# The first modulation columns by halves, and a down product in two parts around the last turn

### What does this kernel compute?

```python
mod = silu(c) @ w_ada[l] + b_ada[l]           # 9 vectors of 1024 a layer: shift, scale, gate x3
h   = rmsnorm(x, g) * (1 + scale) + shift     # first block, before each stage
y   = (silu(h @ wg) * (h @ wu)) @ wd          # feed-forward stage, both blocks
x   = x + gate * y                            # first block (the half is in the stage's factor)
h   = layer_norm(ALPHA * h + 0.5 * y)         # second block, behind each stage
```

### What does the change do?

It has two parts that are independent of each other.

At the start, a unit of `w_ada` is now a row block of half the columns of both shift and scale. The first 8 units give columns 0 to 511 of both, so half of the tokens' features can be modulated after them. VectorE adds up units 0 to 11, and TensorE multiplies units 12 to 15 by `silu(c)` itself. The weights' first chunks are requested when given units have landed, and the order of the first four is changed (first halves of two pairs, then the second halves). TensorE does the three products that need only the first half before the second half's sums. Six matmuls on `vpad` whose results are not used are gone.

At the end of a stage of the second block (`f >= 4`), the last but one down product of tile 1 is cut into its two row blocks, and the turn of the last hidden tile is put between them; the rounded last tile goes to buffers of its own (`late_hi`, `late_lo`) in every stage.

```diff
 # SyncE and GpSimd queues
+                if c == 0:
+                    for u, (start, half) in ((2, (0, 0)), (7, (256, 0)), (10, (0, 1)), (11, (256, 1))):
+                        slot, turn = landing(0, u)
+                        sp.wait_ge(ada_landed[slot], turn * 16)
+                        load_gu(wg, wu, start, half)
+                    load(rows_of(wd, 0), 2)
...
-                ada_unit(u // KT, u % KT, landing(0, u)[0])
+                slot, half, k = landing(0, u)[0], u // KT, u % KT
+                both = a["w_ada"][0].rearrange("(k p) n -> p k n", p=P)[:, k, 0:2 * D].rearrange("p (m n) -> p m n", m=2)
+                pool.dma_start(ada_raw[slot].rearrange("p (m n) -> p m n", m=2), both[:, :, 512 * half:512 * half + 512])\
+                    .then_inc(ada_landed[slot], 16)
 # TensorE, start
+            pe.wait_ge(c_ready, 1)
             first_sums(0)
             turn_x(0, 0, xn)
-            pe.wait_ge(ada_used, KT + 4)
-            for _ in range(6):
-                pe.matmul(ps[:, 3, :], ident[:], flat(vpad)[:, 0:512], start=True, stop=True)
-            first_sums(1)
+            turn_x(0, 1, xn)
+            first_unit(12)
             ffn(0, 0, xn, xn, 1)
...
+                if f == 0:
+                    s0 = take()
+                    x_ready(0, 0, 0)
+                    gate_up(s0, 0, 0)
+                    first_unit(13)
+                    x_ready(0, 1, 0)
+                    used(gate_up(s0, 0, 1))
+                    first_unit(14)
+                    first_unit(15)
+                    first_sums(1)
+                    s2 = take()
+                    gate_up(s2, 0, 0, EARLY)
+                    s1 = take(1)
+                    x_ready(0, 0, 1)
+                    gate_up(s1, 1, 0).then_inc(gu_ready, 1)
+                    x_ready(0, 1, 1)
+                    gate_up(s1, 1, 1).then_inc(chunk_used, 1)
+                    s3 = take(2)
+                    gate_up(s3, 1, 0, EARLY).then_inc(gu_ready, 1)
...
+            def first_unit(u):
+                slot, turn = landing(0, u)
+                k = u % KT
+                pe.wait_ge(ada_landed[slot], turn * 16)
...
+                for m in range(2):
+                    for t in range(4):
+                        col = KT * m + 4 + t
+                        at_ = 512 * m + t * P
+                        last = pe.matmul(ps[:, 3, col:col + 1], ada_raw[slot][:, at_:at_ + P], c_act[:, k:k + 1],
+                                         start=(u == ADA_BY_DVE and m == 0 and t == 0), stop=False, skip_group_check=True)
 # TensorE, end of a stage
-                used(down(*rows_in(sd), 1))
+                norm_behind = f >= 4 and not last
+                if f < 4:
+                    used(down(*rows_in(sd), 1))
+                else:
+                    down_of(sd, 0, 1)
                 made(n, 1)
                 turn_hid((1,))
-                norm_behind = f >= 4 and not last
+                if f >= 4:
+                    used(down_of(sd, 1, 1))
...
-                down(*dw, 1, final=True, between=(lambda: turn_x(c + 1, 0, src_next)) if norm_behind else None)\
+                late = [late_hi[:, k, :] for k in range(2)], [late_lo[:, k, :] for k in range(2)]
+                to_model(*dw, *late, 1, False, True, (lambda: turn_x(c + 1, 0, src_next)) if norm_behind else None)\
                     .then_inc(acc_ready, 1)
 # VectorE, start
-            for u in range(2 * KT):
-                ada_unit(0, u)
...
+            first_steps(range(KT))
             ahead(1)
-            x_lo_a(0, 0)
+            first_cols(0)
+            first_steps((8, 9))
+            x_lo_a(0, 0, (0,))
+            x_lo_a(0, 1, (0,))
+            first_steps((10, 11))
             ahead(2)
+            first_cols(1)
+            ahead(3)
+            x_lo_a(0, 0, (1,))
+            x_lo_a(0, 1, (1,))
```

More of the change, by code:

```diff
@@ L89, in block_kernel @@
         hid_lo = sb("hid_lo", [P, TT, 2, P], F32R)
+        late_hi = sb("late_hi", [P, 2, P], F32R)
+        late_lo = sb("late_lo", [P, 2, P], F32R)
         ident = sb("ident", [P, P])
@@ L265, in block_kernel @@
         cols_summed = sem("cols_summed")
+        first_half_mod = sem("first_half_mod")
         ada_reduced = sem("ada_reduced")
@@ L513, in at_half, with x_at, freed @@
             return 4 * c + (2 * t + half + 1)
+        def x_at(c, t, half):
+            return 2 * half + t + 1 if c == 0 else at_half(c, t, half)
+        ADA_BY_DVE = 12
+        def freed(n):
+            return 3 if n == 1 else n + 1
         def acc_count(c, t, b):
@@ L559, in slot_free @@
                 if wait and at.n >= RAW_RING:
-                    sp.wait_ge(chunk_used, at.n - RAW_RING + 1)
+                    sp.wait_ge(chunk_used, freed(at.n - RAW_RING))
                 return at.raw_slot()
@@ L590, in rows_of, with ffn_start @@
                 return w.rearrange("(f k p) n -> p f k n", p=P, k=2)[:, i, :, :]
-            def ffn_start(wg, wu, late=False):
-                if late:
-                    sp.wait_ge(ada_used, 10)
+            def ffn_start(wg, wu):
                 load_gu(wg, wu, 0, 0)
-                if late:
-                    sp.wait_ge(ada_used, 16)
                 load_gu(wg, wu, 0, 1)
@@ L605, in pair @@
                     load(rows_of(wd, i), 2)
-                for i in range(PAIRS - 2):
+                if c == 0:
[4 more added lines that the diff above has]
+                    load(rows_of(wd, 0), 2)
+                for i in range(1 if c == 0 else 0, PAIRS - 2):
                     pair(i)
@@ L668, in _, with ffn_a @@
                 sp.dma_start(xt[:, t, :], a["x"][0, t * P:(t + 1) * P, :]).then_inc(x_in, 16)
-            def ffn_a(l, i, c, late=False):
-                ffn_start(a["ffn_wg"][l, i], a["ffn_wu"][l, i], late)
+            def ffn_a(l, i, c):
+                if c:
+                    ffn_start(a["ffn_wg"][l, i], a["ffn_wu"][l, i])
                 ffn_rest(a["ffn_wg"][l, i], a["ffn_wu"][l, i], a["ffn_wd"][l, i], c)
-            ffn_a(0, 0, 0, True)
+            ffn_a(0, 0, 0)
             mix_a0()
@@ L990, in x_ready @@
             def x_ready(c, t, half):
-                pe.wait_ge(x_lo_ready, at_half(c, t, half))
+                pe.wait_ge(x_lo_ready, x_at(c, t, half))
             def turn_x(c, t, src):
@@ L1038, in down, with down_of @@
                                 t, first, final, between)
+            def down_of(s, k, t):
+                h, lw = rows_in(s)
+                return to_model(h[:, k:k + 1, :], lw[:, k:k + 1, :], [hid_hi[:, t, k, :]], [hid_lo[:, t, k, :]],
+                                t, False, False)
             def turn_hid(tiles):
@@ L1064, in mod_cols, with entry @@
                     .then_inc(mod_cols_mm, 1)
+            def entry(f, c, src, made):
+                s0 = take()
+                x_ready(c, 0, 0)
+                gate_up(s0, 0, 0)
+                s1 = take(1)
+                x_ready(c, 0, 1)
+                gate_up(s1, 1, 0).then_inc(gu_ready, 1)
+                turn_x(c, 1, src)
+                if f > 4:
+                    s2 = (at.n + 2) % HI_RING, (at.n + 2) % RAW_RING
+                    pe.wait_ge(lo_half, f - 4)
+                    gate_up(s2, 0, 0, EARLY, (0, 1))
+                    pe.wait_ge(lo_ready, at.n + 3)
+                    gate_up(s2, 0, 0, EARLY, (2, 3))
+                else:
+                    s2 = take(2)
+                    gate_up(s2, 0, 0, EARLY)
+                x_ready(c, 1, 0)
+                used(gate_up(s0, 0, 1))
+                x_ready(c, 1, 1)
+                used(gate_up(s1, 1, 1))
+                s3 = take(1)
+                gate_up(s3, 1, 0, EARLY).then_inc(gu_ready, 1)
+                made(0, 0)
+                made(0, 1)
+                turn_hid((0, 1))
+                used(gate_up(s2, 0, 1))
+                used(gate_up(s3, 1, 1))
             def ffn(f, c, src, src_next, grp=None, params=None, last=False):
@@ L1144, in pair @@
                         gates(2)
[L1146 to L1158, removed]
-                else:
[L1160 to L1173, removed]
+                if f == 0:
+                    s0 = take()
+                    x_ready(0, 0, 0)
+                    gate_up(s0, 0, 0)
+                    first_unit(13)
+                    x_ready(0, 1, 0)
+                    used(gate_up(s0, 0, 1))
+                    first_unit(14)
+                    first_unit(15)
+                    first_sums(1)
+                    s2 = take()
+                    gate_up(s2, 0, 0, EARLY)
+                    s1 = take(1)
+                    x_ready(0, 0, 1)
+                    gate_up(s1, 1, 0).then_inc(gu_ready, 1)
+                    x_ready(0, 1, 1)
+                    gate_up(s1, 1, 1).then_inc(chunk_used, 1)
+                    s3 = take(2)
+                    gate_up(s3, 1, 0, EARLY).then_inc(gu_ready, 1)
+                    made(0, 0)
+                    made(0, 1)
+                    turn_hid((0, 1))
```

(98 more changed lines are left out.)

### What did one profiled run look like?

One profiled execution on the slowest core, in us unless ns is written; L12 is line 12 of the kernel. 1 busy time (PEld: TensorE's weight loads), 2 busy tenths in 40 slices (PEclk: granted clock), 3 DMA queues, 4 the chain that ended last, 5 costly groups with the idle time before them and its releaser, 6 DMA issues.

```text
span 2390.3 us, 33494 instructions
## 1 busy us (share of the span) xinstructions
PE 2325.7 (97%) x13617; PEld 2005.7 (84%) x13617; DVE 1673.3 (70%) x1947; ACT 1129.3 (47%) x1398; POOL 319.3 (13%) x421
## 2 busy tenths in 40 slices
PE   5999989999999999999999999999999999999998
PEld 4787868887888988888889999888788899998887
DVE  6998557878886767656577886765655678858555
ACT  3444555445445455444455436454444465355442
POOL 3110201101113000010001830000100006500000
PEclk9999999999999999999999999999999999999999
DMA  9996329968984576555654334566556453444653
GB/s 332 359 335 244 128 87 310 314 220 292 317 314 160 178 229 219 178 181 192 211 164 115 115 118 153 182 200 223 160 193 214 144 158 98 144 133 159 203 194 123
DMA packets 336020, 477.76 MB, mean 200 GB/s; under 512 B 23068, under 2 KB 274299, under 8 KB 335867
## 3 DMA queue, kind: packets, MB, share of 16 engines
q1 hardware_dynamic: 313050, 396.33, 50.4%
q0 software_dynamic: 22816, 79.29, 9.2%
HBM read 474.52 MB, written 1.05 MB: 199 GB/s over the span
## 4 chain that ended last, share of the span: by engine, by line
PE 81%; DVE 6%; DMA 4%; ACT 3%; issue 3%; DVEq 2%; POOL 1%; SPq 0%; POOLq 0%; ACTq 0%
PE ps L970 19%; PE ps L972 19%; PE ps L971 19%; PE ps L1082 11%; PE ps L1084 6%; DMA raw<-in_ffn_wu_dram 2%; DVE w_lo L2390 2%; ACT w_hi L1891 1%; DVE mix_mem L2512 1%; DVEq L2528 1%; PE ps L1659 1%; PE ps L1045 1%; DMA raw<-in_ffn_w_up_dram 1%; DVE parts L2481 1%; POOL n_rstd L773 1%
## 5 line engine op out<-in xcount | busy, mean ns | idle before, releaser
L2390 DVE TENSOR_TENSOR w_lo<-raw,w_hi 128x2048 fp32r<-128x2048 f32 (+1 forms) x376 | 822.9, 2192 | 375.4 <-ACT w_hi L1891 370.8
L1891 ACT ACTIVATE w_hi<-raw 128x2048 fp32r<-128x2048 f32 (+2 forms) x368 | 687.4, 1868 | 554.1 <-DMA raw<-in_ffn_wu_dram 158.5
L1082 PE MATMUL ps<-x_both,w_hi 128*128 128x512 f32 x1120 | 397.3, 399 | 0.0
L970 PE MATMUL ps<-w_hi,x_both 128*128 128x512 f32 x944 | 377.2, 400 | 8.0 <-DVE x_both L2415 7.0
L972 PE MATMUL ps<-w_hi,x_both 128*128 128x512 f32 x944 | 370.0, 392 | 0.0
L971 PE MATMUL ps<-w_lo,x_both 128*128 128x512 f32 x944 | 369.3, 391 | 0.0
L1084 PE MATMUL ps<-x_both,w_lo 128*128 128x256 f32 x1120 | 314.5, 281 | 0.0
L970 PE MATMUL ps<-x_both,w_hi 128*128 128x256 f32 (+1 forms) x992 | 287.6, 290 | 0.5 <-ACT mix_mem L2294 0.4
L972 PE MATMUL ps<-x_both,w_lo 128*128 128x256 f32 (+1 forms) x992 | 282.2, 285 | 0.0
L971 PE MATMUL ps<-x_both,w_hi 128*128 128x256 f32 (+1 forms) x992 | 282.2, 284 | 0.0
L970 PE MATMUL ps<-w_hi,hid_hi 128*128 128x512 f32 x640 | 253.5, 396 | 5.0 <-DVE hid L2600 4.0
(11 more groups left out here) (430 smaller groups left out, 3253.2 us busy)
## 6 DMA issues: line engine op xcount, KB each, us to landing
raw<-in_w_in_dram SPq DMA_DIRECT2D x96, 512.0 KB, 4.6
raw<-in_ffn_wg_dram SPq DMA_DIRECT2D x88, 512.0 KB, 4.7
raw<-in_ffn_wu_dram SPq DMA_DIRECT2D x88, 512.0 KB, 6.0
raw<-in_ffn_w_gate_dram SPq DMA_DIRECT2D x88, 512.0 KB, 4.0
raw<-in_ffn_w_up_dram SPq DMA_DIRECT2D x88, 512.0 KB, 5.1
raw<-in_ffn_wd_dram SPq DMA_DIRECT2D x80, 512.0 KB, 5.3
raw<-in_ffn_w_down_dram SPq DMA_DIRECT2D x80, 512.0 KB, 4.1
spare<-in_w_ada_dram POOLq DMA_DIRECT2D x40, 512.0 KB, 5.9
```

What stands on the lines that cost most here:

```text
L970: pe.matmul(dst, wh, vh, start=start, stop=False, skip_group_check=True)
L1082: pe.matmul(both, h[:, i, col:col + P], x_both[:, :, k, :], start=(k == 0), stop=False, skip_group_check=True)
L1891: return f(w_hi[at.hi_slot()][:, cols], raw[at.raw_slot()][:, cols], ACT.Copy)
L2390: return v.tensor_tensor(w_lo[s][:, cols], raw[s][:, cols], w_hi[at.hi_slot()][:, cols].bitcast(F32), ALU.subtract)
```

### What were the times without the change?

| | |
|---|---|
| time, median of 3 runs | 2397.67 us (2388.83 to 2401.29) |
| profiled execution: its own time | 2392.03 us |
| profiled execution: span | 2390.3 us |
| TensorE matmul busy | 2325.7 us (97%) |
| VectorE busy | 1673.3 us (70%) |
| ScalarE busy | 1129.3 us (47%) |
| TensorE on the chain that ended last | 81% |
| granted TensorE clock, mean | 0.992 |

### Did it help?

The edit cost 0.76% of the run time.

The changed kernel takes 2411.99 us (median of 10 runs, 2406.61 to 2417.82) against 2396.68 us for the kernel before (10 runs, 2384.94 to 2401.29). The ratio is 1.0076, with a 95% interval of 1.0062 to 1.0090: slower by about 18 us by the ratio, by 15 us by the two medians. The profiled execution took 2416.68 us, with a span of 2414.9 us.

The account below looks back on a forecast made before the run. The prediction took loads to bound the kernel at the start, with TensorE and transfers full behind 72 us. About 3 us from the start plus 3.5 us from stage ends made 6 to 7 us: 2391 us, range 2382 to 2400 us.

Parts of the forecast that it names:

- the sum: Whole kernel: about 3 us from the start plus about 3.5 us from four stage ends, 6 to 7 us or 0.3% faster.
- the transfers are full too: Behind 72 us: transfers full at 376 GB/s, so part of the 4 us lead may be lost; 3 us counted.
- The four units on TensorE: At the start, before the second half is ready: four units multiplied by TensorE cost it some 4 us.
- The gain of 8 us: Start: three of eight products, some 8 us of work, done before the second half is ready; about 4 kept by 72 us.
- The start "near 30 us": Start of the kernel: TensorE begins its first product near 30 us, against 39.72 us before.
- the strongest way to the other side: Start: early weight requests delay the second half to 50 us; TensorE ends 6 us later, with the 3.5 us gain 2400 us.
- 3.5 us: Ends of the second block's four feed-forward stages: 0.93 us of TensorE idling each, now filled, gives about 3.5 us.

### Why was the prediction wrong?

The prediction was 2391 us, 0.3% faster; the kernel became 0.76% slower (ratio 1.0062 to 1.0090). The main cause is the first part of the change, by two costs in its order of work: the second weight chunk keeps its ring buffer too long (11.5 to 12.8 us with what goes with it), and units of `w_ada` on TensorE stand in front of the second half (5 to 7 us). With both put back, and VectorE taking units 8 to 11 ahead of the first chunk's rest, the kernel took 2393.25 us against 2393.74 us for the kernel before, ratio 0.9995 (0.9978 to 1.0011).

**The ring was not in the sum, and this is the step that failed most.** The prediction said that behind 72 us "TensorE is full" and "the transfers are full too". It put the new order of the first four chunks at nothing. It is not free: the second pair's first chunk is now loaded second but used up third, because its tile 1 product has to wait behind the first pair's hidden tiles; and requests go round the ring in order, so no later one can pass it. The change's own count says so: it lets the second buffer be filled again only at the third release. The seventh chunk was asked for at 77 us instead of 58, the transfers were 0.32 busy from 60 to 80 us instead of 0.91, and TensorE then waited 5.36 us for a hidden tile that VectorE had to make behind that chunk's rest. With the old order put back (and the third chunk split earlier) the ratio fell from 1.0067 to 1.0019, about 11.5 us. Between the first and the second turn of hidden tiles 8.4 us were saved; another 4.4 us were saved ahead of the first turn, and what part of these is due to the split alone was not tried.

**The four units on TensorE were put in the sum by their length, at "some 4 us", and not by their place.** The profile gives them 2.03 + 1.84 + 1.84 + 1.93 = 7.6 us, some 7 us from start to start. The first of them runs before the first product, where TensorE is idle anyway. The other three, 5.2 us from start to start, stand among the first half's products with the second half's sums behind them, and TensorE takes its program in order: with VectorE's order changed and the later chunks requested last, the last unit landed at 34.7 us and its product ran only at 46.0 us. With units 12 to 15 on VectorE, which idles 9 us just there, the second half's first product came 4.1 us earlier and the ratio fell from 1.0067 to 1.0038, 5 to 7 us. The size in the sum was thus near the delay; the time lost was somewhat more.

**The gain of 8 us did not come.** The prediction saw three of the first eight products done while the second half is still being made ready. Two of these products stand ahead of the second half's sums, so the work that should cover the wait prolongs it: the last unit landed at 44.5 us, and TensorE was at these products until 47.46 us. The second half's first product came at 60.28 us, far behind the near 45 us that the prediction had in mind (the last unit near 40 us and 5 us of sums, modulation and rounding). The start "near 30 us" was wrong as well: it was 37.98 us, since the first chunk, asked for at 12.6 us among the units' transfers, landed only at 29.7 us, and VectorE stood still for 10.63 us waiting for it, with units 8 to 11 behind it in its program. Taking these units first brought the start to 35.0 us, but only 3 us at the second half and 0.1% of the time, within the intervals: on its own this was a minor cost. Even with both costs above put back the lead did not last: the first product was 4.2 us earlier than before, and the first turn 0.8 us later. In between lay the second sums (1.84 us), waits of 1.66 and 1.89 us for the rests of weight chunks, and a second stretch with a granted clock of 0.50 (46.5 to 49.5 us).

From the first chunk's request to its rounding it was 17.1 us, against 10.9 us in the kernel before, while the transfers were 1.04 busy (12 to 30 us). The Trainium skill (DMA: Bandwidth & Descriptors, "Issuing engines are not separate DMA queues") says that transfers asked for by different engines run on the same 16 DMA engines and interleave. The trace agrees as far as it goes; no run took the interleaving apart.

**The loss was named as the strongest way to the other side, but too small.** The prediction gave "6 us later than now" for a second half at 50 us. The direction was right; the reason it gave, late units because of early weight requests, was not: with the later chunks asked for only behind the last unit, that unit landed at 41.9 instead of 44.5 us, and the ratio stayed at 1.0075 (1.0076 with the whole change).

**Two of the waits cost more than their length.** Behind the waits of 2.96 us (at 60.28 us) and 5.36 us (at 88.32 us) TensorE's granted clock is 0.50, its lower level, 1.2 of 2.4 GHz, and the same product takes 0.43 us from start to start instead of 0.23. Behind the wait of 1.50 us at 70.34 us it stays 0.23. Windows and timeline of the changed kernel behind the wait of 5.36 us:

```profile
88.40:92.00 3.60, 3.60 (x9) 2.83 (x10) 3.42 (x4) 1.27 (x1) 1.06 (x2) 0.50 0.53 160
```

```profile
88.91 0.63 PE L990 MATMUL ps<-w_lo,hid_hi 128*128 128x512 f32 x1
89.34 0.63 PE L991 MATMUL ps<-w_hi,hid_lo 128*128 128x512 f32 x1
89.77 0.63 PE L989 MATMUL ps<-w_hi,hid_hi 128*128 128x512 f32 x1
```

From 20 to 100 us the granted clock averages 0.83 in the changed kernel and 0.96 in the one before. The Trainium skill (TensorE: Matmul & The Clock Gate, "Part 1: The HAM clock gate") gives these two levels, the lower one for an idle engine. The trace agrees, with 0.50 behind 5.36 us of idle time. No run took the clock's share apart; it lies within the costs above. The six matmuls on `vpad` that the change drops are no rival here: the kernel before has them and its first product starts at a granted clock of 0.50 too (39.7 to 43.2 us).

**The second part was sized from one stage out of four.** The prediction took 0.93 us of idle time from the last stage and multiplied it by four, on the ground that the hidden tile is made before the turn is due. That holds in the last stage only, which gained 1.05 us. In the other three, VectorE has the rest of one more weight chunk to make (2.29 us), and with it the normalisation of tile 0 and that hidden tile come later; the tile is ready 1.75 us before the last down product in both kernels, and the wait of 1.26 us behind the turn became one of 1.16 us ahead of it. So the rows show a gain of about 1 us where the sum had 3.5 us. Alone, this part measured 1.0000 (0.9982 to 1.0018), which agrees with the rows but is too wide to exclude 3.5 us by itself.

### What carries over to other kernels?

When work is pulled forward in a ring of buffers, ask when each buffer is given back, not only when it is filled: one chunk that is loaded early and used up late stops every request behind it. Filler work for a wait must not stand in the same engine's program ahead of what ends the wait. A gain that repeats over stages is to be read in each stage, since the engine that ends the wait may have other work in front of it in some.

### What did the runs show of the hardware?

A product of a 128x1024 float32 unit with a column of 128x1 (eight matmuls with one moving column, 16 in the profile) takes TensorE 1.84 us at a granted clock of 1.00 (1.70 us to the start of the next), more than the 1.28 us of VectorE's multiply and add over the same unit. Here each of the 16 has its own load of weights, of 0.19 us in the profile: one moving column was no cheap use of TensorE.
